# Mixing the two softmaxes of differential attention before the value product, with the gate product placed between its steps

## The diff under test

It has six parts. (1) The third branch goes by pairs of maps, 16 in the first layer and 8 in the second: two score matmuls into two banks of one PSUM tensor, one maximum over both, two exps, one mix `p0 + (-lambda * s0 / s1) * p1` on VectorE, and one set of transposes, one copy, one value product and one output scaling for the pair. (2) The gate product of this branch is cut into units of three matmuls that stand between the pairs; in the second layer its first half stays ahead of attention. Its silu moves behind the attention, and all tiles are normalised and gated after the last pair. (3) The conditioning products stand at pairs 0, 1, 2, 3, 5, 7 (first layer) and ahead of and at pair 1 (second layer), and the order of the weight transfers follows. (4) The gain of the output norm is applied with the split of the turned output, no longer to z by GpSimd, which now makes the low part of the z weights instead (but for one half, which VectorE keeps). (5) In the first block the memory rows are turned inside the first projection between levels, and VectorE takes up its level work in another order. (6) x comes in two transfers, each with a semaphore.

```diff
@@ weight_chunks: order of the transfers
-                add_split(("z", l, b), C_Z + 512 * b, 512, "z", l, b, 3)
-            if branch == "diff":
-                if l + 1 < LAYERS:
+                if branch == "diff" and l + 1 < LAYERS:
                     add_conditioning(l + 1, range(4))
-                add_conditioning(l, range(4, 6))
+                    add_conditioning(l, range(4, 6))
+                src = cols(win, C_Z + 512 * b, 512)
+                after.append((("z", l, b, "s0"), src[:, 0:KT_S, :], ("first", "z", l, b)))
+                if branch == "diff" and l + 1 == LAYERS:
+                    add_conditioning(l, range(4, 6))
+                after.append((("z", l, b, "s1"), src[:, KT_S:KT_D, :], ("z", l, b, 3)))
@@
-    return {4 * i + 3: step for i, step in enumerate(todo + [(l, 4), (l, 5)])}
+    return dict(zip((0, 1, 2, 3, 5, 7) if todo else (-1, 1), todo + [(l, 4), (l, 5)]))
+
+GATE_UNITS = [{10: 6, 11: 5, 12: 5, 13: 6, 14: 5, 15: 5}, {3: 2, 4: 2, 5: 2, 6: 1, 7: 1}]
@@ load_program
-    sp.dma_start(k.x_rows, w["x"][0].rearrange("(t p) d -> p t d", p=P)).then_inc(k.x_loaded, 16)
+    for t in range(TT):
+        sp.dma_start(k.x_rows[:, t, :], w["x"][0, P * t:P * t + P, :]).then_inc(k.x_loaded[t], 16)
@@ tensor_program
+    def memory_steps(part, pair):
+        if part == 0:
+            turn_normed("mem", pair)
...
-        if n == 1:
-            turn_normed("mem", 0)
         level_scores(2 * n)
         conditioning(0, n)
-        if n == 1:
-            turn_normed("mem", 1)
...
+        def paired_attention():
+            todo = head_pairs(l)
+            def scores(n):
+                ...
+                banks = [use(bank, k.pair_mixed, l, t, h) for bank in PAIR_BANKS[n % 2]]
+                for j in range(2):
+                    rows = slice(64 * j, 64 * j + 64)
+                    mm = nc.tensor.matmul(banks[j][:, 0:keys], k.qt[rows, h, P * t:P * t + P], k.kt[rows, h, 0:keys],
+                                          start=True, stop=True)
+            ...
+            units = 0
+            if l + 1 == LAYERS:
+                conditioning(*conditioning_steps(l)[-1])
+                gate_units(0, KT_D)
+                units = KT_D
+            for t in tiles_of(l, "q"):
+                if l + 1 == LAYERS or t < 2:
+                    turn_heads("diff", "q", t)
+            scores(0)
+            for n in range(len(todo) + 1):
+                if n + 1 < len(todo):
+                    scores(n + 1)
+                if n >= 1:
+                    values(n - 1)
+                if n in conditioning_steps(l):
+                    conditioning(*conditioning_steps(l)[n])
+                if l + 1 < LAYERS and n in (5, 6):
+                    turn_heads("diff", "q", n - 3)
+                if n in GATE_UNITS[l]:
+                    gate_units(units, GATE_UNITS[l][n])
+                    units += GATE_UNITS[l][n]
+                if n < len(todo):
+                    turn(n)
+                ...
@@ scalar_program
+            def pair_exp(n):
+                ...
+                for j in range(2):
+                    wait(k.max_ready, "diff", l, t, h, j)
+                    at = 2 * (n % 2) + j
+                    bank = k.banks[PAIR_BANKS[n % 2][j]][:, 0:keys]
+                    ins = activate(k.pair_probs[:, n % 2, 0:keys] if j == 0 else bank, bank, ACT.Exp,
+                                   bias=k.nmax[:, at:at + 1], scale=k.q_rstd[:, t, 2 * h + j:2 * h + j + 1],
+                                   accum_out=k.psums[:, at:at + 1])
...
+                for t in tiles_of(l, "q"):
+                    ...
+                    activate(k.sz[b][:, t, :], k.bank_of["z", l, b, t] if t >= 2 else k.sz[b][:, t, :], ACT.Silu)\
@@ vector_program
+            def pair_max(n):
+                ...
+                then(v.tensor_reduce(nmax, k.psum[:, first:first + 2, 0:keys], X_AXIS, ALU.max, negate=True))
+                for j in range(2):
+                    v.tensor_scalar(nmax[:, j:j + 1], nmax[:, j:j + 1], k.q_rstd[:, t, 2 * h + j:2 * h + j + 1], None, ALU.mult)\
...
+            def pair_mix(n):
+                ...
+                then(v.reciprocal(rs, k.psums[:, at:at + 2]))
+                then(v.tensor_scalar(k.pair_ratio, rs[:, 1:2], k.neg_lam, k.psums[:, at:at + 1], ALU.mult, ALU.mult))
+                v.scalar_tensor_tensor(out=k.pair_probs[:, n % 2, 0:keys], in0=k.banks[PAIR_BANKS[n % 2][1]][:, 0:keys],
+                                       scalar=k.pair_ratio, in1=k.pair_probs[:, n % 2, 0:keys], op0=ALU.mult, op1=ALU.add)\
...
+                pair_max(0)
+                for n in range(len(pairs) + 1):
+                    if n + 1 < len(pairs):
+                        pair_max(n + 1)
+                    if n >= 1:
+                        pair_out(n - 1)
+                    if n < len(pairs):
+                        pair_mix(n)
+                    ...
+                for t in tiles_of(l, "q"):
+                    gate_normed(t)
@@ gpsimd_program
             if branch == "diff":
-                wait(k.lam_dots, l)
-                at, n = ROWV["diff_subln_g_2"]
-                for t in tiles_of(l, "q"):
-                    wait(k.z_read, l, b, t)
-                    z4 = k.sz[b][:, t, :].rearrange("p (h d) -> p h d", h=4)
-                    g.tensor_tensor(z4, z4, k.rowv[:, at:at + n].unsqueeze(1).to_broadcast([P, 4, P]), ALU.mult)\
-                        .then_inc(k.z_scaled.sem, k.z_scaled.step(l, t))
+                low_parts(*(halves("z", l, b) if l + 1 < LAYERS else [("z", l, b, "s1")]))
...
             for key in [*halves("gm", l, b, 0), ("gm", l, b, 1, "s0")]:
-                if key in normed_out:
-                    out_power(normed_out[key])
+                if key == (("gm", 0, 2, 0, "s1") if l == 0 else ("gm", 1, 2, 1, "s0")):
+                    for t in tiles_of(l, "q"):
+                        out_power(t)
+                    wait(k.branch_gated, l, b, 3)
```

More of the change, by code:

```diff
@@ L198, in conditioning_steps, with gate_unit, head_pairs @@
     todo = [(l + 1, n) for n in range(4)] if l + 1 < LAYERS else []
-    return {4 * i + 3: step for i, step in enumerate(todo + [(l, 4), (l, 5)])}
+    return dict(zip((0, 1, 2, 3, 5, 7) if todo else (-1, 1), todo + [(l, 4), (l, 5)]))
+GATE_UNITS = [{10: 6, 11: 5, 12: 5, 13: 6, 14: 5, 15: 5}, {3: 2, 4: 2, 5: 2, 6: 1, 7: 1}]
+def gate_unit(l, n):
+    pair, rest = divmod(n, 2 * KT_D)
+    part, rest = divmod(rest, KT_D)
+    tile, c = divmod(rest, KT_S)
+    return tiles_of(l, "q")[2 * pair + tile], part, c
+def head_pairs(l):
+    return [(t, h) for t in tiles_of(l, "q") for h in range(UNITS // 2)]
 def attention_units(l):
@@ L535, in turn_conditioning @@
         rows = k.ada_first if l == 0 else k.ada_rows
-        transposes(("ada t", l, n), [rows[:, n % 2, P * f:P * f + P] for f in range(4)], (k.ada_taken, l, n))
+        transposes(("ada t", l, n), [rows[:, n % 2, P * f:P * f + P] for f in range(4)], (k.ada_taken, l, n),
+                   bank=None if l == 0 else "T0")
     nc = k.nc
@@ L945, in attention, with turn, values, gate_units @@
                     values(n - 1)
[L946 to L950, removed]
+        def paired_attention():
+            todo = head_pairs(l)
+            def scores(n):
+                t, h = todo[n]
+                keys = 512 if t >= 2 else TOK
+                if h == 0:
+                    wait(k.heads_turned, "diff", l, "q", t, 0)
+                banks = [use(bank, k.pair_mixed, l, t, h) for bank in PAIR_BANKS[n % 2]]
[3 more added lines that the diff above has]
+                                          start=True, stop=True)
+                mm.then_inc(k.scores_done.sem, k.scores_done.step("diff", l, t, h))
+            def turn(n):
+                t, h = todo[n]
+                wait(k.pair_mixed, l, t, h)
+                transposes(("p", "diff", l, t, h), [k.pair_probs[:, n % 2, P * c:P * c + P] for c in range(4 if t >= 2 else 2)],
+                           (k.probs_turned, "diff", l, t, h), bank="T0")
+            def values(n):
+                t, h = todo[n]
+                wait(k.probs_turned, "diff", l, t, h)
+                bank = k.bank_of["pv", "diff", l, t, h] = use("O0", k.pair_out, l, t, h)
+                last = 3 if t >= 2 else 1
+                for c in range(last + 1):
+                    mm = nc.tensor.matmul(bank[:, 0:P], k.pair_probs_t[:, n % 2, P * c:P * c + P], k.v[:, c, P * h:P * h + P],
+                                          start=(c == 0), stop=(c == last))
+                mm.then_inc(k.pv_done.sem, k.pv_done.step("diff", l, t, h))
+            def gate_units(first, count):
+                for unit in range(first, first + count):
+                    t, part, c = gate_unit(l, unit)
+                    kt = KT_S * part + c
+                    if kt == 0:
+                        k.bank_of["z", l, 2, t] = use("T1" if t % 2 == 0 else "O1", k.z_copied if t < 2 else k.z_read, l, 2, t)
```

(137 more changed lines are left out.)

119 lines of the change are left out of this document (76 added, 43 removed).

## The computation

```
def diff_attend(q, k, v, lam, scale):        # 4 heads, 2 maps (m) each, d = 64, value width 128
    s = einsum('bqhmd,bkhmd->bhmqk', q, k) * scale
    p = softmax(s, axis=-1)
    a = p[:, :, 0] - lam * p[:, :, 1]
    return einsum('bhqk,bkhv->bqhv', a, v)

def diff_finish(o, subln_g, lam_init):
    return rms_norm_2(o, subln_g) * (1.0 - lam_init)

y = y + sigmoid(g_diff) * ((o_diff * silu(z_diff)) @ w_br_l[2])
```

## Where the time went without the edit

| | before |
|---|---|
| time, median of 3 runs | 1789.83 us (1789.66 to 1793.69) |
| time of the profiled execution | 1793.15 us |
| its span | 1791.2 us |
| PE busy | 1666.0 us (93%) |
| DVE, ACT, POOL busy | 830.8, 618.0, 488.5 us |
| chain that ended last, by engine | PE 79%, DVE 10%, ACT 4%, issue 3% |

### One profiled run, no edit

How to read it: one execution, slowest core, us unless ns; L and a number is a source line. 1 busy time by engine, 2 the same in 40 slices (tenths; PEclk the granted TensorE clock), 3 DMA queues, 4 the chain that set the end, 5 groups by cost and what they waited for, 6 DMA issues and landing times.

```text
span 1791.2 us, 22313 instructions
## 1 busy us (share of the span) xinstructions
PE 1666.0 (93%) x8724; PEld 1239.7 (69%) x8724; DVE 830.8 (46%) x1517; ACT 618.0 (35%) x1045; POOL 488.5 (27%) x284
## 2 busy tenths in 40 slices
PE   6999998999998999999899998899988998999897
PEld 6886886334336867896678886577866785688576
DVE  6675643121217547124563442654576615444454
ACT  3432452000113345132551233542233623533452
POOL 0330000000013350131801343322335243534624
PEclk9999999999999999999999999999999999899999
DMA  7763555999983220121211225512325031143522
GB/s 250 256 214 116 187 218 221 414 391 411 401 326 119 93 96 1 50 84 48 71 48 51 81 82 201 197 48 91 107 71 188 25 113 51 68 140 95 211 89 88
DMA packets 90657, 269.21 MB, mean 150 GB/s; under 512 B 5568, under 2 KB 9920, under 8 KB 83904
## 3 DMA queue, kind: packets, MB, share of 16 engines
q1 hardware_dynamic: 90560, 267.86, 41.0%
HBM read 266.80 MB, written 1.05 MB: 150 GB/s over the span
## 4 chain that ended last, share of the span: by engine, by line
PE 79%; DVE 10%; ACT 4%; issue 3%; POOL 2%; DMA 1%; POOLq 0%; SPq 0%; ACTq 0%; DVEq 0%
PE bank L390 11%; PE bank L392 11%; PE bank L391 11%; PE bank L774 6%; PE bank L502 6%; PE bank L928 5%; PE bank L477 3%; PE bank L794 3%; PE bank L749 2%; PE bank L1023 2%; PE bank L1025 2%; PE bank L1024 2%; PE bank L805 2%; PE bank L433 2%; PE bank L432 2%
## 5 line engine op out<-in xcount | busy, mean ns | idle before, releaser
L390 PE MATMUL bank<-split_ring,h_hi 128*128 128x512 f32 (+2 forms) x896 | 346.7, 387 | 12.3 <-DVE h_lo L1602 5.1
L392 PE MATMUL bank<-split_ring,h_lo 128*128 128x512 f32 (+2 forms) x896 | 343.0, 383 | 0.0
L391 PE MATMUL bank<-split_ring,h_hi 128*128 128x512 f32 (+2 forms) x896 | 342.9, 383 | 0.0
L2436 POOL TENSOR_TENSOR split_ring<-weights_qt_kt,split_ring 128x2048 fp32r<-128x2048 f32 (+2 forms) x34 | 145.8, 4290 | 457.6 <-ACT split_ring L1069 438.9
L1069 ACT ACTIVATE split_ring<-weights_qt_kt 128x2048 fp32r<-128x2048 f32 (+2 forms) x86 | 159.6, 1858 | 180.7 <-DMA weights_qt_kt<-in_w_in 97.1
L390 PEld LDWEIGHTS bank<-split_ring,h_hi 128*128 128x128 f32 x896 | 170.2, 190 | 45.6 <-issue 6.6
L392 PEld LDWEIGHTS bank<-split_ring,h_lo 128*128 128x128 f32 x896 | 170.0, 190 | 31.8
L391 PEld LDWEIGHTS bank<-split_ring,h_hi 128*128 128x128 f32 x896 | 170.4, 190 | 31.2 <-issue 0.5
L2403 POOL TENSOR_TENSOR small<-small 128x1 f32<-128x1 f32 (+3 forms) x53 | 55.3, 1044 | 341.9 <-DVE small L1567 161.1
L1069 ACT ACTIVATE head_rows<-bank 128x512 f32<-128x512 f32 (+2 forms) x95 | 48.9, 530 | 271.0 <-PE bank L392 85.0
L928 PE MATMUL bank<-v,probs 128*128 128x128 f32 x960 | 141.9, 289 | 0.0
(11 more groups left out here) (306 smaller groups left out, 2854.5 us busy)
## 6 DMA issues: line engine op xcount, KB each, us to landing
weights_qt_kt<-in_w_in SPq DMA_DIRECT2D x72, 1024.0 KB, 5.1
weights_qt_kt<-in_w_up_flat SPq DMA_DIRECT2D x16, 2048.0 KB, 11.8
weights_qt_kt<-in_w_down_flat SPq DMA_DIRECT2D x16, 2048.0 KB, 11.4
weights_qt_kt<-in_w_gate_flat SPq DMA_DIRECT2D x16, 2048.0 KB, 9.7
weights_qt_kt<-in_w_ada SPq DMA_DIRECT2D x12, 2048.0 KB, 8.1
weights_qt_kt<-in_w_br SPq DMA_DIRECT2D x12, 1024.0 KB, 7.5
weights_qt_kt<-in_w_kv SPq DMA_DIRECT2D x8, 1024.0 KB, 5.1
weights_qt_kt<-in_w_out SPq DMA_DIRECT2D x8, 1024.0 KB, 5.1
```

The costliest lines, as they stand in the source:

```text
L390: nc.tensor.matmul(out, h_hi, w_hi[:, c, :], start=(kt == 0), stop=False)
L391: nc.tensor.matmul(out, h_hi, w_lo[:, c, :], start=False, stop=False)
L392: mm = nc.tensor.matmul(out, h_lo, w_hi[:, c, :], start=False, stop=(kt == KT_D - 1))
L2436: g.tensor_tensor(k.split_ring[:, slot, 0:n], k.pool6[:, slot * SLOT:slot * SLOT + n], k.split_ring[:, slot, HALF:HALF + n].bitcast(F32), ...
```

## Timing with the edit

The edit cost 0.75% of the run time.

| | before | after |
|---|---|---|
| time, median of 4 runs each | 1791.03 us (1789.66 to 1793.69) | 1804.24 us (1802.88 to 1807.51) |
| ratio to before, 95% interval | | 1.0075 (1.0062 to 1.0087) |
| profiled execution, its span | 1793.15 us, 1791.2 us | 1802.88 us, 1801.0 us |
| mean granted clock of TensorE | 0.984 | 0.974 |

A forecast was written before the change was run, and what follows sets the result against it. The prediction took TensorE to bound the kernel where the change acts. Gains of 25 us (first layer), 13 (second) and 2 (start, memory rows), less 9 given back, made 31 us: 1759 us, 1747 to 1775 in 8 cases of 10.

The forecast's parts named there:

- TensorE bounds the kernel there, so work taken off it is time: Third branch's attentions: TensorE bounds, with 66.5 and 36.8 us busy of 79 and 43; half the transposes and value products go.
- A pair costs 3.5 us in the second layer: Second layer's attention: VectorE about 3.2 us and ScalarE 2.6 us per pair of 512 keys; eight pairs make 28 us.
- 76 us for attention and gate product in the first layer, 3.5 us of it idle: First layer, third branch: 72.5 us of PE work plus 3.5 us idle, where both took 101 us; 25 us gained.
- 13 us gained in the second layer: Second layer's attention and gate product: 28 us of pairs, 7.5 us ahead, 5 us filling and draining; 41 us against 54.
- 9 us given back: Late gating and GpSimd's wait before the gm split: 4 us first layer, 2 second; early conditioning transfers before gate weights: 3 us.
- 2 us from the start and the memory rows: First block: the start and the memory rows give a gain of 2 us.
- The way to the other side, 1795 us: Both layers: late ring slots hold back z and gm weights, pairs run at 5 us; 36 us lost; chance of slower 0.05.

## Review

### Why the prediction was wrong

The prediction was 1759 us (1747 to 1775), a gain of 31 us. The time went from 1791.0 to 1804.2 us.

**The main cause: the loop of a pair got longer than that of the two maps it replaced, and TensorE's clock fell because it had less to do.** Per pair of 512 keys the changed kernel runs mix, transposes, scores of the next pair, their double maximum, output scaling and the next mix one after another: 5.02 us at full clock. Two maps took 4.46 us before. TensorE has half the transposes and value products. It waits up to 2.7 us in a pair of the first layer and 4.2 us ahead of the first transposes of the second, and its granted clock falls to 0.5 of full in places (window means of 0.67 to 0.89), where the scores, transposes and values on the loop take twice as long. With the pairs kept, but the gate product ahead of attention and the gating between the pairs as before, the kernel took 1818.3 us, 26 us more than before, at 6.87 us a pair. The same kernel with 44 us of useless matmuls in the pairs took 1802.6 us at 5.04 us a pair: some 16 of the 26 us came back with the clock, and the rest is left at full clock. Taking the transposes out of the loop and the output scaling from ahead of the mix, with no instruction added or removed, brought the changed kernel from 1804.2 to 1795.5 us. How much of the fall of the clock comes from the conditioning products, which the change drew together in the first pairs, was not tested. In the profiled executions the forecast was missed by 41 us, and 38 of them lie in the two stages that hold attention and the gate product.

Point by point:

- *TensorE bounds the kernel there, so work taken off it is time.* This is the step that failed. In pairs of 512 keys TensorE did nearly bound the kernel before (4.2 us of work in a step of 4.46), but the loop through TensorE, VectorE and ScalarE was the full 4.46 us long, so less work on TensorE could not shorten the step by more than the change shortened that loop. The change made the loop longer. The traces bear out the removed work (recorded value products 29.4 to 17.1 us, transposes 17.3 to 9.1 us), and it bought no time.
- *A pair costs 3.5 us in the second layer.* The same step in its own terms: 3.5 us forecast, 5.0 us measured. It was summed from VectorE's load (3.2 us) and ScalarE's (2.6 us), as if pairs overlapped freely. The sizes of the operations were about right (the double maximum 1.225 us, exps 0.78 and 0.74 us). The order of the queues was left out: VectorE takes the next maximum ahead of this mix, and TensorE takes the next scores behind the last transposes, so the latencies add to 5.0 us.
- *76 us for attention and gate product in the first layer, 3.5 us of it idle.* The gate matmuls stand only in pairs 10 to 15, where TensorE was busy 36.7 of 38.1 us; pairs 0 to 9 had 17 us of idle and clocks of 0.89 and 0.78. Attention took 98 us. With the projection of q, the stage fell from 127.2 to 122.7 us: 4.5 us gained and not 25.
- *13 us gained in the second layer.* With the projection of q, the stage went from 70.9 to 78.8 us. Moving half of the gate product away from the projection of q saved nothing there. Before the scores TensorE had to wait for the heads of q anyway, which turned at 1675.2 us before and at 1677.2 us after, behind the weight transfer, its splits, the powers and the rotation by GpSimd. Attention then took 50.7 us against 44.6.
- *9 us given back.* The first layer's stage behind attention lost 7.6 us (forecast 4), the second layer's 1.7 us (forecast 2), and TensorE waited 2.7 us for the early conditioning transfer (forecast 3). GpSimd's wait for the gated tiles was taken for a cost. It protects more than it costs: without it the kernel took 1812.8 us, 8.6 us more, as VectorE's gating took 16.0 us instead of 4.7.
- *2 us from the start and the memory rows.* 3.1 us in the trace of the changed kernel, and 0.6 to 5.0 us in six others with the same first block: about right.
- *The way to the other side, 1795 us.* It named the pair chain at 5 us, which is what the second layer shows. It also named late ring slots, which no wait of TensorE of that size bears out, and it did not name the clock. With 0.05 for any slower kernel, it had the smaller chance and was the one that came.

The Trainium skill, "TensorE: Matmul & The Clock Gate", section "What's actually happening", has the array's clock set by how busy TensorE has been recently. The trace agrees: with TensorE recorded busy for 20.5 of 28 us (itself stretched by the half clock) the granted clock was 0.50, and with the extra matmuls (25.0 of 28 us busy) it was 1.00.

What moving the gate product and the gating was worth together comes out as well: with pairs, the kernel takes 1818.3 us with the gate product ahead of attention and 1804.2 us with it between pairs. The change to pairs cost more (26 us) than this placement won (14 us). What each of the two was worth was not separated: with the gating alone moved behind the last pair, executions of one program lay between 1804 and 1824 us.

### What to carry to other kernels

Before work is taken off the busiest engine, write out the loop of one step through all queues in their order, before and after. An engine can be busy for nine tenths of a step and the loop be just as long: then less work on that engine saves nothing, and can cost its clock. Put filling work where the idle time is (here the first ten pairs and not the last six, which no run tried). A wait that looks like lost time may keep two engines from slowing each other, so time both engines before taking it out.

### What the runs showed of the hardware

- TensorE's granted clock fell to 0.50 of full in a loop in which no single wait was long: 1.7 us of idle in each 6.87 us, for at least 28 us on end. Eight more matmuls of 128x512 in each pair held it at 1.00. A slow clock lengthens the loop that slows it, so adding 44 us of work saved 15.7 us.
- One program fell to either side of this: with the gate product ahead and the gating behind, five executions took 1804.4 us at a mean clock of 0.972 and 1819 to 1824.5 us at 0.957 to 0.959.
- VectorE's gating operation (two inputs in SBUF) took 0.35 us alone and up to 4.80 us while GpSimd cast and subtracted. Only four of sixteen were slow, each ending some 0.14 us behind an operation of GpSimd, whose own times stayed (1.90 and 4.64 us). In the changed kernel it went the other way: beside VectorE's subtractions of 128x2048 GpSimd's cast took 4.0 us instead of 1.9. The durations fit engines that take turns by whole operations; no run tests this by itself. The Trainium skill, "GPSIMD Engine Reference", section "1. Specifications", says that GpSimd shares its SBUF interfaces with VectorE and names VectorE instructions with two SBUF inputs among those that contend; the runs agree.
